# Earlier fourth pair of split buffers in a fused decoder layer, with one load buffer less and three small moves of work

## The chip, the cores and the metric

The kernel runs as one program on all 8 cores of a Trainium2 chip. Each core computes 128 of the 1024 tokens, and no core waits for another one. The metric is the device time of one execution in microseconds (us), that of the slowest core. Three runs of the kernel before took 1016.24 to 1017.0 us, with a median of 1016.54.

The engines of a core are TensorE (PE in the rows: matmuls; its weight loads are PEld), VectorE (DVE), ScalarE (ACT), GpSimd (POOL) and SyncE (SP), which here only issues transfers. Each engine runs its own list of instructions in order. They wait for each other by semaphores.

## The reference

One decoder layer in float32, with 1024 tokens of width 1024:

```
proj = x @ w_in                                  # q|k|v, RWKV-7 columns, gate_a|gate_b
A = causal differential attention(q, k, v), per-head RMS norm, @ w_da_proj
B = RWKV-7 time mixing (16 heads of 64, a recurrence over the tokens), @ w_rw_proj
mixed = sigmoid(gate_a) * A + sigmoid(gate_b) * B
x = layer_norm(alpha * x + mixed @ w_mix_out)
m = layer_norm(mem);  ck, cv = m @ w_ckv         # 256 memory tokens
x = layer_norm(alpha * x + softmax((x @ w_cq) ck^T / 16) cv @ w_co)
x = layer_norm(alpha * x + (silu(gate) * up) @ w_ffn_out)      # gate|up = x @ w_ffn_in, 2816 wide
```

## The kernel before

**Products in three matmuls.** A float32 product is computed from two rounded parts of each operand, `high` and `low`: high x high, high x low and low x high (`product`, lines 282 to 284). So each weight matrix goes through three stages for every *item* of 128 rows (128x1024 numbers, 512 KB): SP loads it into a raw buffer (line 252), ScalarE copies it to a `high` buffer with rounding (line 260), VectorE subtracts to get the `low` one (line 266), and TensorE uses both. The class `Split` keeps the list of all items. Three semaphores order the items: a raw buffer is loaded again when the low part of its last item is done; a pair of high and low buffers is written again when TensorE has used its last item (`used`).

**The buffers.** There are three split pairs. From an item on that is given to `Split` (`wide_from`) there is a fourth; in the kernel before this is the item `("cv", 2)`, in the last stage. The raw buffers of the late items are a ring of `WINDOW` = 10 (`late_raw`), to which the last stage adds `MORE` = 4 (`more_raw`) from the item `own_from` on.

**Three stages**, one block of instructions each, with a barrier between them. The attention stage (to about 270 us) begins with the projection of the values for all tokens: it runs over 8 slices k, and each has 8 tiles of 3 matmuls of 128x512. Before that TensorE runs three matmuls of zeros, one small matmul of the bias rows, which waits for a transfer (line 435), and five more matmuls of zeros (line 437); a float32 matmul of that size is two records in the profile.

The recurrence stage (to about 813 us) runs over 8 pairs of heads, each in 4 groups n. Every group is a fixed list of steps of the recurrence. Between them stand *slots*, 9 in a group, that hold other work: projections of the next pair, and for the last pair (i = `PAIRS`) the *late* items, in the order of the list `LATE`: `da` 0 to 7, `gate_a` 0 to 7, `gate_b` 0 to 7, `ck` 0 to 7, `rw` 0 to 3. Late item t has the slot `LATE_SLOT[t]`. TensorE multiplies it there, while ScalarE and VectorE split item t + 2 in the same slot (`late_step`). `late_step` also has the other work of the last pair: the moments and the norm of the memory rows (slots 11 to 15), and in slot 19 the multiplication of the attention branch by its gate (line 2000) with a memset. The step of the recurrence behind slots 0 and 1 of a group (line 2124, `turned_inverse`) is waited for by TensorE's `join32` (line 1388).

SP's own list is written out by hand in the recurrence stage: small transfers of the recurrence (`gather`, `scatter`), and between them batches of late items. `ASKED` = `FIRST` + `WINDOW` sets which item is the first one behind the load of the memory rows (`key_rows`, line 1063). At its end `prefetch` loads the items of the next stage up to `own_from`.

The own stage (to the end) computes the rest for the core's 128 tokens. Here `split_to(key)` on ScalarE and VectorE splits all items up to that key; between these calls stands the work on the activations, which are turned by TensorE and split as well (`turned_high`, line 2601, and `turned_low`, line 2694). `("mix", k)` are the weights of the output projection.

Of the kernel before, what the change touches and what calls it, by code (L numbers as in the profile page):

```python
# [21 lines left out]
P = 128  # L22
# [7 lines left out]
D = 1024  # L30
# [306 lines left out]
def attention_stage(nc, m, d, lora, weights):  # L337
    PS, cols, keep, xh, xl = m.PS, m.cols, m.keep, m.xh, m.xl
    GROUP = 4 * P
    with ExitStack() as ctx:  # L340
# [87 lines left out]
        def _(pe):  # L428
# [7 lines left out]
            for _ in range(5):  # L436
                mm(PS[:, 0, :], own_zero[:, 0:P], own_zero[:, 0:HALF], start=True, stop=True)
# [359 lines left out]
def recurrence_stage(nc, m, d, lora, weights):  # L797
# [16 lines left out]
    with ExitStack() as ctx:  # L814
# [67 lines left out]

        mem = weights.keys
# [980 lines left out]
        def _(dve):  # L1864
# [102 lines left out]
            def late_step(slot):  # L1967
# [23 lines left out]
                elif slot == 13:  # L1991
                    norm_memory(0)
                    dve.wait_ge(mem_normed, 1)
                    memory_moments(1)
                elif slot == 15:
                    norm_memory(1)
                elif slot == 19:
                    dve.wait_ge(late_out, 4)
                    attn = m.attn_out[:, :, :].rearrange("p a n -> p (a n)")
                    v.tensor_tensor(attn, sig[:, :], attn, ALU.mult).then_inc(merged, 1)  # L2000
                    dve.wait_ge(merged, 1)
                    v.memset(gate_up[0:UP_TOP, 1, :], 0.0)
                elif slot in (21, 29):
                    part = (21, 29).index(slot)
                    ks = slice(part * KT // 2, (part + 1) * KT // 2)
                    dve.wait_ge(mem_hi, part + 1)
                    v.tensor_tensor(weights.memT[1][:, ks, :], mem_scaled_to[part], weights.memT[0][:, ks, :],
                                    ALU.subtract).then_inc(mem_lo, 1)
# [245 lines left out]
class Weights:  # L2254
# [6 lines left out]
    WINDOW = KT + 2  # L2261
    MORE = 4

    def __init__(self, nc, ctx, sem, m, d):
# [60 lines left out]
        self.split = Split(nc, sem, items, raw_of, 3, whole, self.at["cv", 2])  # L2325
# [16 lines left out]
        self.split.raw[2:2 + self.WINDOW] = [raw[:, j, :] for j in range(self.WINDOW)]  # L2342

# [10 lines left out]
def own_stage(nc, m, d, stored, sem, weights, gate_b):  # L2354
# [7 lines left out]
    with ExitStack() as ctx:  # L2362
        def sb(name, shape, dt=F32):
            return ctx.enter_context(nc.sbuf_tensor(name, shape, dt))
# [6 lines left out]
        for part, buffers in (("high", split.high), ("low", split.low)):  # L2371
            buffers.append(sb("fourth_" + part, [P, D], F32R)[:, :])
# [203 lines left out]
        def _(act):  # L2576
# [4 lines left out]
            def split_to(key):  # L2581

                while todo[0] <= at[key]:
                    split.hi(act, todo[0])
                    todo[0] += 1
# [33 lines left out]
            split_to(("mix", 1))  # L2619
# [53 lines left out]
        def _(dve):  # L2673
# [47 lines left out]
            split_to(("mix", 1))  # L2721
# [127 lines left out]
```

## Time and profile before

| | |
|---|---|
| runs: median (lowest to highest) | 1016.54 us (1016.24 to 1017.0) |
| profiled execution: its own time; its span | 1018.45 us; 1016.9 us |
| spans of the eight cores | 1005.3 to 1016.9 us |
| mean granted clock of TensorE, cores | 0.983 to 0.990 of full |
| core 6: PE busy | 957.8 us (94%) |
| core 6: DVE, ACT, POOL busy | 576.4 (57%), 471.8 (46%), 266.4 us (26%) |
| moved by transfers in core 6 | 123.88 MB, mean 122 GB/s |

The span is the time from the first to the last instruction of a core. Busy TensorE time is of pipelined matmuls and not a measure of its peak. An idle stretch of an engine is shown with what ended it. The granted clock is the share of TensorE's 2.4 GHz that it was given in a stretch; it has two levels, 2.4 and 1.2 GHz.

### The profile page before, as it was taken

What the parts mean: (1) busy time and instruction counts of PE and PEld (TensorE: products, weight loads), DVE (VectorE), ACT (ScalarE), POOL (GpSimd) and SP (SyncE); (2) the same over time, 40 slices, a digit from 0 to 9 for tenths busy, and PEclk for the clock granted to TensorE, in tenths of its full rate; (3) what the DMA queues carried; (4) which work ended last, traced back from release to release, by engine and by line L of the source; (5) the groups of instructions that cost most, each with busy time, mean ns of one, the idle gap of its engine ahead of it and who ended that gap; (6) DMA issues with size and microseconds to landing.
All of it is one profiled execution on the core that took longest, in us unless ns stands there. A gap on an engine that the chain in (4) does not pass through costs nothing. (4 is left out here: it accounts for less than half of the span.)

```text
span 1016.9 us, 29788 instructions; the slowest of 8 cores (1005.3 to 1016.9 us)
## 1 busy us (share of the span) xinstructions
PE 957.8 (94%) x11180; PEld 726.9 (71%) x11180; DVE 576.4 (57%) x996; ACT 471.8 (46%) x747; POOL 266.4 (26%) x656
## 2 busy tenths in 40 slices
PE   7999999999999899999999999998889998889995
PEld 4888667787777667777777767766668777768884
DVE  3320155565353546555565746567764569579986
ACT  3220124343544526354544444454565355558774
POOL 0210000000005655555555555555530000000000
PEclk8999999999999989999999999999999999999998
DMA  7941241100254202222222222224876199859993
GB/s 188 197 125 42 72 114 43 43 22 21 50 128 103 56 13 42 49 43 50 46 50 46 51 47 49 48 59 136 296 237 212 43 275 343 292 155 313 308 335 131
DMA packets 142394, 123.88 MB, mean 122 GB/s; under 512 B 71552, under 2 KB 112272, under 8 KB 142256
## 3 DMA queue, kind: packets, MB, share of 16 engines
q1 hardware_dynamic: 122864, 109.60, 37.6%
q0 software_dynamic: 2064, 6.62, 3.0%
q10 hardware_dynamic: 17328, 5.77, 2.6%
q8 instruction: 93, 1.52, 0.7%
q14 instruction: 45, 0.37, 0.1%
HBM read 115.13 MB, written 6.83 MB: 120 GB/s over the span
## 5 line engine op out<-in xcount | busy, mean ns | idle before, releaser
L282 PE MATMUL PS<-x_high,high 128*128 128x512 f32 x400 | 176.6, 442 | 2.4 <-DVE low L266 2.4
L284 PE MATMUL PS<-x_high,low 128*128 128x512 f32 x400 | 157.9, 395 | 0.0
L283 PE MATMUL PS<-x_low,high 128*128 128x512 f32 x400 | 157.7, 394 | 0.0
L266 DVE TENSOR_TENSOR low<-late_raw,high 128x1024 fp32r<-128x1024 f32 (+1 forms) x91 | 109.2, 1210 | 47.3 <-ACT high L260 44.0
L2217 POOL TENSOR_TENSOR substitution_term<-blocks_inverted,blocks 64x15 f32<-64x15 f32 (+7 forms) x240 | 94.8, 395 | 90.9 <-DMA blocks<-maps_out 58.8
L260 ACT CAST high<-late_raw 128x1024 fp32r<-128x1024 f32 (+1 forms) x91 | 93.6, 1039 | 49.1 <-PE PS L284 32.8
L282 PEld LDWEIGHTS PS<-x_high,high 128*128 128x128 f32 x400 | 75.3, 188 | 46.1 <-issue 28.5
L2219 POOL TENSOR_TENSOR blocks_inverted<-blocks_inverted,substitution_term 64x15 f32<-64x15 f32 (+7 forms) x240 | 86.5, 360 | 34.4
L284 PEld LDWEIGHTS PS<-x_high,low 128*128 128x128 f32 x400 | 75.5, 189 | 17.5
L283 PEld LDWEIGHTS PS<-x_low,high 128*128 128x128 f32 x400 | 76.0, 190 | 10.1 <-issue 0.5
L282 PE MATMUL PS<-high,turned_high 128*128 128x512 f32 (+1 forms) x122 | 48.0, 394 | 7.3 <-DVE turned_low L2694 6.5
L2238 POOL TENSOR_TENSOR turned_inverse<-inverse_blocks_by_head,const_sb 128x128 f32<-128x128 f32 x64 | 31.0, 506 | 88.7 <-DMA inverse_blocks_by_head<-blocks_back 75.0
L2191 POOL MEMSET inverse<- 128x128 f32 x1 | 0.2, 204 | 203.5 <-POOLq L171 203.5
L282 PE MATMUL PS<-high,x_high 128*128 128x512 f32 x128 | 50.2, 392 | 0.0
L284 PE MATMUL PS<-high,x_low 128*128 128x512 f32 x128 | 49.8, 389 | 0.0
L283 PE MATMUL PS<-low,x_high 128*128 128x512 f32 x128 | 49.8, 389 | 0.0
L2081 DVE TENSOR_TENSOR joined<-PS,const_sb 128x128 f32<-128x128 f32 x64 | 18.5, 289 | 55.1 <-PE PS L1440 18.8
L284 PE MATMUL PS<-high,turned_low 128*128 128x512 f32 (+1 forms) x122 | 47.0, 385 | 0.0
L283 PE MATMUL PS<-low,turned_high 128*128 128x512 f32 (+1 forms) x122 | 47.0, 385 | 0.0
L1815 ACT COPY from_state_and_values<-PS 128x512 f32<-128x512 f32 x32 | 18.7, 585 | 49.0 <-PE PS L1419 43.5
L1808 ACT COPY a_and_values<-PS 128x256 f32<-128x256 f32 x32 | 11.8, 370 | 63.7 <-PE PS L1342 37.6
L266 DVE TENSOR_TENSOR low<-raw,high 128x1024 fp32r<-128x1024 f32 (+1 forms) x28 | 33.6, 1199 | 13.8 <-ACT high L260 13.7
(374 smaller groups left out, 2169.2 us busy)
## 6 DMA issues: line engine op xcount, KB each, us to landing
raw<-in_w_in SPq DMA_DIRECT2D x31, 512.0 KB, 5.2
late_raw<-in_w_ffn_in SPq DMA_DIRECT2D x30, 512.0 KB, 11.0
late_raw<-in_w_in SPq DMA_DIRECT2D x16, 512.0 KB, 11.4
late_raw<-in_w_ffn_out SPq DMA_DIRECT2D x16, 512.0 KB, 14.8
late_raw<-in_w_ckv SPq DMA_DIRECT2D x15, 512.0 KB, 9.1
extra_raw<-in_w_in SPq DMA_DIRECT2D x13, 512.0 KB, 5.8
more_raw<-in_w_ffn_in SPq DMA_DIRECT2D x10, 512.0 KB, 11.8
maps_out<-update_maps ACTq DMA_DIRECT2D x32, 128.0 KB, 3.4
```

The lines of the kernel that those rows point to most:

```text
L260: self.nc.scalar.copy(self.parts(n)[0], self.view(self.raw, self.raw_of[n], shape)).then_inc(self.hi_out, 1)
L266: self.nc.vector.tensor_tensor(low, self.view(self.raw, self.raw_of[n], shape), high, ALU.subtract).then_inc(self.lo_out, 1)
L282: mm(out, left[0], right[0], start=start, stop=False, skip_group_check=shared)
L283: mm(out, left[0], right[1], start=False, stop=False, skip_group_check=shared)
L284: return mm(out, left[1], right[0], start=False, stop=stop, skip_group_check=shared)
L1808: a.copy(rhs[:, ahead % 2, :, :, 0:CHUNK], quads(both(FRONT, 0, P))).then_inc(at_out, 1)
L1815: a.copy(QW[:, :, :, :].rearrange("p h l n -> p h (l n)"), both(CHAIN, 0, 2 * P)).then_inc(qw_out, 1)
L2081: return v.tensor_tensor(joined[:, :, :, :].rearrange("p h l n -> p h (l n)"), both(*at_level, 2 * ODD), m.half(H_LEVEL + level).unsqueeze ...
L2191: nc.gpsimd.memset(TC32[:, :, :, ODD:CHUNK], 0.0).then_inc(inverse_zeroed, 1)
L2217: chain.link(nc.gpsimd.tensor_tensor(part, inv[:, 0:c, j:j + 1].to_broadcast([CHUNK, c, n]), lt[:, j:j + 1, c:BLOCK].to_broadcast([CHUNK, ...
L2219: ins = nc.gpsimd.tensor_tensor(inv[:, 0:c, c:BLOCK], inv[:, 0:c, c:BLOCK], part, ALU.add)
L2238: ins = nc.gpsimd.tensor_tensor(TH[:, n % 2, cc, :, :].rearrange("p l (b i) -> p l b i", i=BLOCK), src.unsqueeze(2).to_broadcast([P, 2, NB ...
```

## The change

Five things are changed. The five matmuls of zeros behind the bias rows go. The fourth split pair exists from `LATE[10]` on, which is `("gate_a", 2)`: its high buffer takes the place of one of the ten late raw buffers, its low buffer lies on `values_prev`, which is free by then, and in the own stage it moves to a place of its own. `WINDOW` falls to 9 and `MORE` rises to 5, so the own stage still has 14 raw buffers, but `ASKED` and `own_from` come one item earlier. The gating of the attention branch goes from slot 19 to slot 20. In the own stage ScalarE and VectorE split `("mix", 1)` behind the turned activations and not ahead of them.

```
-            for _ in range(5):
-                mm(PS[:, 0, :], own_zero[:, 0:P], own_zero[:, 0:HALF], start=True, stop=True)
...
+        split.low.append(nc.alloc_sbuf_tensor_at("fourth_low", [P, D], F32R, offset=vprev_at)[:, :])
...
-                elif slot == 19:
+                elif slot == 20:
                     dve.wait_ge(late_out, 4)
                     attn = m.attn_out[:, :, :].rearrange("p a n -> p (a n)")
                     v.tensor_tensor(attn, sig[:, :], attn, ALU.mult).then_inc(merged, 1)
...
-    WINDOW = KT + 2
-    MORE = 4
+    WINDOW = KT + 1
+    MORE = 5
+    WIDE = 10
...
-        self.split = Split(nc, sem, items, raw_of, 3, whole, self.at["cv", 2])
+        self.split = Split(nc, sem, items, raw_of, 3, whole, self.at[self.LATE[self.WIDE]])
+        assert all(self.split.part_of[self.at["cv", k]] < 3 for k in range(2))
...
+        self.split.high.append(at_window("fourth_high", [P, D], F32R)[:, :])
...
-        for part, buffers in (("high", split.high), ("low", split.low)):
-            buffers.append(sb("fourth_" + part, [P, D], F32R)[:, :])
+        split.low[3] = sb("fourth_low2", [P, D], F32R)[:, :]
...
-            split_to(("mix", 1))
+            split_to(("mix", 0))
             split.wait_used(act, at["rw", KT - 1])
             turned_high(by_tile(pair(2)), 0)
...
-            split_to(("mix", 1))
+            split_to(("mix", 0))
             turned_low(by_tile(pair(2)), T_MIX)
```

VectorE's list, in the last pair around slots 19 and 20. `low<-late_raw,high` is the low part of an item, `attn_out<-sigmoid_decay` the gating, `turned_inverse` the step that TensorE's `join32` waits for. Before:

```order
L266 TENSOR_TENSOR low<-late_raw,high 128x1024 [waits o_high_ready] x2
L2000 TENSOR_TENSOR attn_out<-sigmoid_decay,attn_out 128x1024 [waits a_pad_in]
L2002 MEMSET gate_up 96x512 [waits a_own_in]
L2124 TENSOR_TENSOR turned_inverse<-PS,turned_inverse 128x8x16 [waits r_t_mm]
L2075 TENSOR_SCALAR state<-PS,chunk_end_decay 128x64 [waits r_news_mm]
L266 TENSOR_TENSOR low<-late_raw,high 128x1024 [waits o_high_ready]
L2081 TENSOR_TENSOR joined<-PS,const_sb 128x128 [waits r_x_mm,r_turn32_mm]
```

Now:

```order
L266 TENSOR_TENSOR fourth_low<-late_raw,fourth_high 128x1024 [waits o_high_ready]
L266 TENSOR_TENSOR low<-late_raw,high 128x1024 [waits o_high_ready]
L2123 TENSOR_TENSOR turned_inverse<-PS,turned_inverse 128x8x16 [waits r_t_mm]
L2074 TENSOR_SCALAR state<-PS,chunk_end_decay 128x64 [waits r_news_mm]
L266 TENSOR_TENSOR low<-late_raw,high 128x1024 [waits o_high_ready]
L1999 TENSOR_TENSOR attn_out<-sigmoid_decay,attn_out 128x1024 [waits a_pad_in]
L2001 MEMSET gate_up 96x512 [waits a_own_in]
L2080 TENSOR_TENSOR joined<-PS,const_sb 128x128 [waits r_x_mm,r_turn32_mm]
```

The gating and the memset stand behind the step, the state and one more low part, and still ahead of the join.

SP's list around the load of the memory rows (`key_rows`). `late_raw<-in_w_in` are the loads of `gate_a` and `gate_b`. Before:

```order
L1019 DMA inverse_blocks_by_chunk<-blocks_back 64x8x16
L252 DMA late_raw<-in_w_in 128x1024 x4
L1002 DMA blocks<-maps_out 64x16x16 [waits r_packed1]
L1063 DMA key_rows<-in_mem 128x2x1024
L252 DMA late_raw<-in_w_in 128x1024 [waits o_low_ready] x12
```

Now:

```order
L1018 DMA inverse_blocks_by_chunk<-blocks_back 64x8x16
L252 DMA late_raw<-in_w_in 128x1024 x3
L1001 DMA blocks<-maps_out 64x16x16 [waits r_packed1]
L1062 DMA key_rows<-in_mem 128x2x1024
L252 DMA late_raw<-in_w_in 128x1024 [waits o_low_ready] x13
```

One load, `gate_a` 3, has gone from the batch ahead of the memory rows to the one behind them, and it now waits for the low part of `da` 2. In the same way the load of `rw` 6 is no longer the last one of `prefetch`; it is the first one of the own stage.

VectorE's list in the own stage, from the merge of the two branches (`residual_sum<-lora,PS`, `attn_out<-attn_out,residual_sum`) to the split of the turned activations (`turned_low`). Before:

```order
L2720 TENSOR_TENSOR attn_out<-attn_out,residual_sum 128x512 [waits a_rel_mm]
L266 TENSOR_TENSOR low<-more_raw,high 128x1024 [waits o_high_ready] x2
L2694 TENSOR_TENSOR turned_low<-PS,turned_high 128x512 [waits a_lora_mixed] x2
L266 TENSOR_TENSOR fourth_low<-late_raw,fourth_high 128x1024 [waits o_high_ready]
L266 TENSOR_TENSOR low<-late_raw,high 128x1024 [waits o_high_ready] x3
```

Now:

```order
L2721 TENSOR_TENSOR attn_out<-attn_out,residual_sum 128x512 [waits a_rel_mm]
L266 TENSOR_TENSOR low<-more_raw,high 128x1024 [waits o_high_ready]
L2695 TENSOR_TENSOR turned_low<-PS,turned_high 128x512 [waits a_lora_mixed] x2
L266 TENSOR_TENSOR low<-more_raw,high 128x1024 [waits o_high_ready]
L266 TENSOR_TENSOR fourth_low<-late_raw,fourth_high 128x1024 [waits o_high_ready]
L266 TENSOR_TENSOR low<-late_raw,high 128x1024 [waits o_high_ready] x3
```

One low part, that of `mix` 1, has gone behind the two turned ones.

## Rows read from the trace of the kernel before

**Rows 1.** The page: its head.

```profile
span 1016.9 us, 29788 instructions; the slowest of 8 cores (1005.3 to 1016.9 us)
```

**Rows 2.** Waits of PE, 690 to 1017 us: total, times, longest us.

```profile
PE PS L282 <- DVE turned_low L2694: 6.5, 4, 2.2
```

**Rows 3.** Timeline of PE, 749 to 758: start, us, instruction, idle before.

```profile
753.21 0.46 PE L1388 MATMUL PS<-turned_inverse,update_maps 64*64 64x32 f32 x16 [3.36 <-DVE turned_inverse L2124]
```

**Rows 4.** Timeline of PE and its weight loads, 0 to 30 us.

```profile
11.94 6.67 PE L437 MATMUL PS<-attn_turned 128*128 128x512 f32 x10
...
17.58 0.19 PEld L437 LDWEIGHTS PS<-attn_turned 128*128 128x128 f32 x1 [0.24 <-issue]
18.01 0.19 PEld L282 LDWEIGHTS PS<-high,x_high 128*128 128x128 f32 x1 [0.24 <-issue]
...
19.15 0.39 PE L282 MATMUL PS<-high,x_high 128*128 128x512 f32 x1
...
29.37 0.39 PE L282 MATMUL PS<-high,x_high 128*128 128x512 f32 x1
```

**Rows 5.** Windows: length, busy of PE, PEld, DVE, ACT, POOL, PEclk, DMA share, GB/s.

```profile
16.00:17.00 1.00, 1.00 (x3) 0.38 (x2) 0.13 (x1) 0.00 (x0) 0.00 (x0) 0.89 1.02 367
...
750.00:755.00 5.00, 1.79 (x53) 1.70 (x54) 4.76 (x9) 2.30 (x3) 2.64 (x3) 0.85 0.76 151
755.00:760.00 5.00, 5.00 (x50) 3.85 (x50) 3.98 (x7) 1.54 (x3) 0.00 (x0) 0.81 1.05 350
```

**Rows 6.** Timeline of DVE, 0 to 30 us.

```profile
19.33 1.23 DVE L266 TENSOR_TENSOR low<-extra_raw,high 128x1024 fp32r<-128x1024 f32 x1 [3.20 <-ACT high L260]
```

**Rows 7.** Timeline of SP's queue, 640 to 830 us.

```profile
709.76 2.78 SPq L252 DMA_DIRECT2D late_raw<-in_w_in  x4
...
720.35 0.69 SPq L1063 DMA_DIRECT2D key_rows<-in_mem  x1
721.13 12.92 SPq L252 DMA_DIRECT2D late_raw<-in_w_in  x12
```

**Rows 8.** Timeline of ACT, 690 to 830 us.

```profile
729.28 1.05 ACT L260 CAST high<-late_raw 128x1024 fp32r<-128x1024 f32 x1 [3.46 <-DMA late_raw<-in_w_in]
```

**Rows 9.** Timeline of DVE, 705 to 742 us.

```profile
726.51 1.30 DVE L266 TENSOR_TENSOR low<-late_raw,high 128x1024 fp32r<-128x1024 f32 x1
727.76 1.29 DVE L1957 BATCH_NORM_STATS2 mem_stats<-key_rows 128x6 f32<-128x512 f32 x2
...
730.44 1.27 DVE L266 TENSOR_TENSOR low<-late_raw,high 128x1024 fp32r<-128x1024 f32 x1
732.43 1.23 DVE L266 TENSOR_TENSOR low<-late_raw,high 128x1024 fp32r<-128x1024 f32 x1 [0.71 <-ACT high L260]
```

**Rows 10.** Timeline of DVE, 734 to 760 us.

```profile
749.57 1.23 DVE L266 TENSOR_TENSOR low<-late_raw,high 128x1024 fp32r<-128x1024 f32 x1 [3.84 <-ACT high L260]
750.72 1.48 DVE L2000 TENSOR_TENSOR attn_out<-sigmoid_decay,attn_out 128x1024 f32<-128x1024 f32 x1
...
752.84 0.22 DVE L2124 TENSOR_TENSOR turned_inverse<-PS,turned_inverse 128x128 f32<-128x128 f32 x1
...
754.30 0.28 DVE L2081 TENSOR_TENSOR joined<-PS,const_sb 128x128 f32<-128x128 f32 x1
```

**Rows 11.** Timeline of DVE, 833 to 845 us.

```profile
837.09 2.35 DVE L266 TENSOR_TENSOR low<-more_raw,high 128x1024 fp32r<-128x1024 f32 x2
839.36 1.28 DVE L2694 TENSOR_TENSOR turned_low<-PS,turned_high 128x512 fp32r<-128x512 f32 x2
```

**Rows 12.** Timeline of PE, 834 to 842 us.

```profile
840.20 0.47 PE L282 MATMUL PS<-high,turned_high 128*128 128x512 f32 x1 [2.25 <-DVE turned_low L2694]
```

**Rows 13.** Timeline of ACT, 833 to 845 us.

```profile
837.44 1.19 ACT L2601 CAST turned_high<-PS 128x512 fp32r<-128x512 f32 x2 [3.47 <-PE PS L2478]
```

**Rows 14.** Transfers by line: count, KB each, median us from issue to landing.

```profile
more_raw<-in_w_rw_proj SPq DMA_DIRECT2D x1, 512.0 KB, 4.6
```

**Rows 15.** Waits of PE in core 5, 920 to 1017 us.

```profile
PE PS L282 <- DVE low L266: 3.3, 6, 0.9
```

## The prediction

> **What bounds the kernel now.** I read the page first, then the waits of TensorE, then the timelines of the four places that the diff touches. All rows are of core 6, the slowest, unless a group says otherwise. The span is 1016.9 us [rows 1], and TensorE is busy for 94% of it, so time is won only where TensorE stands still or does work that nobody needs. In the view of waits the reader is to see that after 690 us the longest single item is the wait for the split of activations (`turned_low`, 6.5 us in 4 pieces) [rows 2], and there is a pause of 3.36 us in one piece [rows 3]. Weights' splits on ScalarE and VectorE are elsewhere just ahead of TensorE. The sum is made against the profiled execution: 1018.45 us for a span of 1016.9, so 1.55 us lie around it. It is 1.91 us above the median of the runs (1016.54).
>
> **Part 1: five idle matmuls at the start go.** In before, TensorE runs them as ten records from 11.94 us, and the weights of the projection's first product are loaded at 18.01 [rows 4]. Both of its operands have been split long before. The pitch of two weight loads at the end of the series is 18.01 - 17.58 = 0.43 us a record [rows 4]; that is at full clock (2.4 GHz), since the granted clock has a mean of 0.89 in the slice 16 to 17 us [rows 5], so it rose from half at 16.2. Before that a record takes twice as long. Now the products start at 11.94, through the same half-clock time: (16.2 - 11.94) / 0.43 = 10 products are done at half clock. A product at full clock takes (29.37 - 19.15) / 45 = 0.227 us [rows 4], at half clock about the 0.43 that a record takes at full. The clock rises when it did, so what is saved is the idle work counted at full clock: ten records, 10 x 0.43 = 4.3 us. The other way round it is 4.5: in before the ten products would be done at 18.4 + 10 x 0.227 = 20.7, now at 16.2. Nothing behind it catches up: the first 48 products (two k slices) last until 16.2 + 38 x 0.227 = 24.8 us, and the third slice's weights, the latest operand on that path, are split from 19.33 for 1.23 us, to 20.56 [rows 6]. Everything later in the projection is released by TensorE's own progress, so it moves along. Bounds: 4.3 - 3.4 = 0.9 us, if the half-clock time stretched by the low stretch that this trace shows later (3.4 us at half clock, which cost 1.7 [rows 5]) and the products stalled for 1.7 more; and 4.5 above. I take 4.3, from the records themselves.
>
> The Trainium skill ("TensorE: Matmul & The Clock Gate", Part 1) says that the array runs at half clock by default and that activity releases it; by that rule the idle matmuls are there to spare the real ones the slow clock, and taking them out speaks against the change. By the row just named it does not: the array is as busy as before, with products in the idle records' place. Its measured start-to-start of 426.7 ns cold and 215.7 ns warm for 512 columns would make the ten products 4.27 us, an estimate from that page that leaves the sum as it is.
>
> **Part 2: nine load buffers in place of ten.** The order of SP's queue shows the place: the fourth load of gate A's weights (`gate_a` 3) moves from a batch issued at 709.76 to behind the load of `mem`, issued at 720.35; it becomes the first of the series at 721.13 [rows 7]. What took that place in before (`gate_a` 4) was waited for by ScalarE until 729.28, 3.46 us [rows 8]. In before VectorE makes the low part of `gate_a` 3 from 726.51 to 727.81 [rows 9], and TensorE uses it soon after. Now: high part at 729.3 for 1.05, low part for 1.30, ready at 731.7, which is 3.9 us late. Behind it VectorE has 2.63 us of unbroken work (memory moments among it, 1.29) before the next low part at 730.44 [rows 9], so the lateness is handed on to the next weights and from there to the joins that TensorE needs. Pauses of VectorE give part of it back: 0.71 us before the low part at 732.43 [rows 9]. Bounds: 0 (it lands in time) and 3.9 (nothing given back). I take 2.5: 3.9 less 0.7, and less another 0.7 for the rest of gate A's pauses and for the batch ahead of `mem`, which is one transfer shorter.
>
> The Trainium skill ("DMA: Bandwidth & Descriptors", the fixed cost and its fit) puts a transfer at 2.0 us and its bytes by 436 GB/s. For `mem` and this load together, 1.57 MB, that is 5.6 us as an estimate by the page, so the load would be there by 726.7 and the stall would be gone. The trace has 8.15 us from 721.13 to 729.28 for just these bytes, and that is used in the sum [rows 7, 8]; the page's rule stands among the rivals.
>
> **Part 3: the fourth split pair from the tenth late item on.** It lets ScalarE begin a high part one item earlier. It pays only where ScalarE waits for TensorE to free a pair *and* TensorE then waits for that split. In gate A's stretch ScalarE waits for the landing instead [rows 8], and after gate B the splits are ahead of TensorE. I take 0; bounds 0 and -1.0 (one high part of 1.05 us earlier).
>
> **Part 4: merging the attention gate one slot later.** VectorE runs a low part at 749.57, then the merge at 750.72 (1.48 us) and a memset, and only at 752.84 the update that TensorE waits for: the pause of 3.36 us [rows 3, 10]. With the merge one slot on, the update runs at 750.72, right behind the low part, 2.1 us sooner. VectorE's total up to the join at 754.30 is unchanged, so its later results come no sooner; TensorE, ahead by 2.1 us, has two weight items between and then meets them with little to spare. The granted clock falls behind this pause: means of 0.85 and 0.81 in the slices from 750 and from 755 us [rows 5] are 1.5 + 1.9 = 3.4 us at half (1.2 GHz), which costs TensorE 1.7 us. A shorter pause may spare that, but VectorE's unchanged results would cap the gain. I take -2.1; bounds 0 and -3.8 (with the clock).
>
> **Part 5: the second `mix` item's split behind the turned activations.** VectorE runs two low parts from 837.09 (2.35 us) and then the turned ones at 839.36; TensorE has waited 2.25 us when it starts at 840.20 [rows 11, 12]. With one low part ahead, the first turned part (half of 1.28 us) starts at 838.3 and TensorE at 839.0. Then the second item is late: ScalarE's turned high parts end at 838.6 [rows 13], the high part takes 1.05 and the low part 1.2, so it is ready at 841.0; before, TensorE came to it six products after 840.20, 841.6. Gain 0.6; bounds 0 and -1.2.
>
> **Part 6: one load moves behind the stage's barrier** (`rw` 6, now the first on the queue). Its like, first on that queue in before, landed 4.6 us after issue [rows 14]; SP's other loads come one later. It is hidden by the splits of cross values and of `rw` 4 and 5 that come first. I take 0; above, 2.7 us, the third of the 8.15 us that `mem` and one load took [rows 7, 8].
>
> **The sum**: -4.3 + 2.5 + 0 - 2.1 - 0.6 + 0 = -4.5 us. 1018.45 - 4.5 = 1013.95 for an execution like the profiled one; less 1.91, **1012.0 us**.
>
> **Rivals.**
> A. *The moved load lands in time.* For it: the page's fit; against: the 3.46 us wait that ScalarE spent on just that place of the queue. Then part 2 is 0: -7.0, 1009.5 us.
> B. *The late load is paid in full and its pause lowers the clock.* For it: the fall behind the pause of 3.36 us [rows 3, 5]; against: VectorE's pauses, and a stall that comes in several pieces. Part 2 is 3.9 + 1.7 = 5.6, the sum -1.4: 1015.1 us, no change.
> C. *The start gives little*, since products do not raise the clock as the idle matmuls did, or wait for operands: part 1 is 0.9, the sum -1.1: 1015.4 us.
> D. *Slower: transfers become the bound of the last stage.* The load behind the barrier puts every later one 2.7 us back; from the point where ScalarE waits for landings in `mix` and onwards, each one is felt. Core 5 shows what this looks like in the feed-forward part: TensorE waits 3.3 us there in 6 pieces [rows 15]. If the slowest core had that on top, with the 2.7 us, and B's 5.6: -4.3 + 5.6 - 2.1 - 0.6 + 2.7 + 3.3 = +4.6, 1021.1 us. It needs the buffers' loss to decide both places; against it, ScalarE in core 6 waits there mostly for VectorE and TensorE.
> The first part not doing what it says is in C; the fourth pair doing nothing is in the forecast.
>
> **How the numbers follow.** Forecast 0.48, A 0.18, B 0.16, C 0.10, D 0.08. A measurement of this kernel tells about 0.2% (2.0 us) from no change. Faster by more: the forecast's range is 1010 to 1014, all of it but a little, A whole, some of B and C: 0.75. Within 0.2%: most of B and C, 0.17. Slower: D, 0.08. The range from 1008.5 to 1015.8 takes in A, B and C and leaves out D and the far ends.
>
> **What would show it.** In the trace of after: the first product at 11.9 us and the one that stood at 29.37 4.3 us sooner; ScalarE's wait for `gate_a` 3 until about 729 less the shift, and TensorE's place in gate B only 1.8 us ahead (4.3 less 2.5); the pause at the update 1.2 to 1.3 us in place of 3.36; the first `mix` product after a wait of 1.0. It is wrong if the lead of 4.3 us is gone by 690 us, if the pause in gate A is absent (A) or over 5 us with the clock (B), or if ScalarE waits for landings from `mix` on (D).

## The result, and the profile after

The changed kernel takes 0.9888 of the time of the kernel before, with a 95% interval of 0.9857 to 0.9919: some 11 us less, 8 to 15 by the interval. The forecast of 4.5 us less has the right sign and less than half of the size. Set on the 1016.54 us of before, the ratio gives 1005.2 us (1002.0 to 1008.3), below the range of 1008.5 to 1015.8 that the prediction had given. The changed kernel's own median in this comparison is 1008.5, on the edge of that range, but only because the kernel before took some 1020 us in it and not 1016.54. A second comparison on another chip gave 0.9916 (0.9871 to 0.9961). In the profiled execution (1005.96 us) every core is shorter: the page's head has a span of 1004.4 us where [rows 1] has 1016.9, and core 6, which had been the slowest, went from 1016.9 to 1003.9.

```profile
span 1004.4 us, 29768 instructions; the slowest of 8 cores (991.8 to 1004.4 us)
```

The rows that answer to those of before are of core 6 again. At the start (timeline of PE: start, us, instruction, idle before) the first product stands at 11.13 us, and the first ones run at half clock: records are 0.43 us apart until 15.97, then 0.23.

```profile
9.76 1.43 PE L435 MATMUL PS<-pick_sb,rel 32*8 32x384 f32 x2 [3.17 <-DMA future_sb<-in_future]
11.13 0.80 PE L282 MATMUL PS<-high,x_high 128*128 128x512 f32 x1
...
15.56 0.57 PE L283 MATMUL PS<-low,x_high 128*128 128x512 f32 x1
15.97 0.40 PE L284 MATMUL PS<-high,x_low 128*128 128x512 f32 x1
16.21 0.40 PE L282 MATMUL PS<-high,x_high 128*128 128x512 f32 x1
```

In gate B, VectorE's update (L2123) stands right behind the low part and the merge (L1999) behind the next one; the pause of TensorE that was 3.36 us [rows 3] is 1.30. Two new short ones follow. First VectorE, then TensorE's idle rows of the stretch:

```profile
737.87 1.23 DVE L266 TENSOR_TENSOR low<-late_raw,high 128x1024 fp32r<-128x1024 f32 x1 [3.55 <-ACT high L260]
739.01 0.28 DVE L2123 TENSOR_TENSOR turned_inverse<-PS,turned_inverse 128x128 f32<-128x128 f32 x1
...
740.83 1.77 DVE L1999 TENSOR_TENSOR attn_out<-sigmoid_decay,attn_out 128x1024 f32<-128x1024 f32 x1
```

```profile
739.44 0.43 PE L1387 MATMUL PS<-turned_inverse,update_maps 64*64 64x32 f32 x16 [1.30 <-DVE turned_inverse L2123]
...
745.46 0.47 PE L282 MATMUL PS<-high,own_x_high 128*128 128x512 f32 x1 [0.59 <-DVE low L266]
747.73 0.47 PE L282 MATMUL PS<-fourth_high,own_x_high 128*128 128x512 f32 x1 [0.64 <-DVE fourth_low L266]
```

At `mix`, VectorE has one low part ahead of the turned ones, and TensorE waits 1.11 and then 0.36 us where it waited 2.25 in one piece [rows 12]:

```profile
824.13 1.22 DVE L266 TENSOR_TENSOR low<-more_raw,high 128x1024 fp32r<-128x1024 f32 x1
825.27 1.28 DVE L2695 TENSOR_TENSOR turned_low<-PS,turned_high 128x512 fp32r<-128x512 f32 x2
826.71 1.23 DVE L266 TENSOR_TENSOR low<-more_raw,high 128x1024 fp32r<-128x1024 f32 x1 [0.16 <-ACT high L260]
```

```profile
826.10 0.47 PE L282 MATMUL PS<-high,turned_high 128*128 128x512 f32 x1 [1.11 <-DVE turned_low L2695]
...
828.09 0.47 PE L282 MATMUL PS<-high,turned_high 128*128 128x512 f32 x1 [0.36 <-DVE low L266]
```

The buffer trade shows best in core 3. SP issues the load of `mem` at 705.07 and the moved one as the first of a series at 706.51. ScalarE waits for its landing 4.49 us, and TensorE 2.43 (in that order: SP's queue, ScalarE, TensorE). Cores 1, 5 and 7 have such a gap as well (2.31, 1.40 and 1.42 us). In cores 0, 2, 4 and 6, TensorE does not wait ahead of this product, though ScalarE does, by 0.17 to 1.48 us. The expectations below speak of three cores with a gap; core 7 is the fourth.

```profile
705.07 1.34 SPq L1062 DMA_DIRECT2D key_rows<-in_mem  x1
706.51 10.92 SPq L252 DMA_DIRECT2D late_raw<-in_w_in  x10
```

```profile
709.11 1.06 ACT L260 CAST fourth_high<-late_raw 128x1024 fp32r<-128x1024 f32 x1
714.66 1.05 ACT L260 CAST high<-late_raw 128x1024 fp32r<-128x1024 f32 x1 [4.49 <-DMA late_raw<-in_w_in]
```

```profile
717.18 0.47 PE L282 MATMUL PS<-high,own_x_high 128*128 128x512 f32 x1 [2.43 <-DVE low L266]
```

**How the runs are measured below.** The slowest of eight cores varies more between executions than most effects here are large. So beside the ratio each experiment has the *mean core*: for each core the mean of its spans over all runs beside those of before on the same chip, then the mean of the eight, with its standard error. In some executions the cores of one die run much of the time at a lower clock, so such executions are left out of the ratios, and the spans of cores with a mean clock under 0.98 out of the mean core. And each profile is cut into stretches between two fixed instructions of TensorE, named by where core 6 of before has them; the numbers are means over eight cores unless a sentence says otherwise. *Low clock* is the time in a stretch at 1.2 GHz; it mostly comes in pieces of 3.4 us, and each costs at most 1.7 (at `mix`, cores with one piece take 1.6 us longer than cores with none). "Without half its low clock" is a stretch less half of that time, what it would take at full clock.

### The profile page after: what moved, and what is told of

The parts are those of the page before. It is cut to its first block and busy times, and to the rows that moved or that the text cites. A ratio compares the mean times of both kernels' runs of the same rounds, so it can differ in the third digit from the quotient of the medians.

```text
span 1004.4 us, 29768 instructions; the slowest of 8 cores (991.8 to 1004.4 us)
## 1 busy us (share of the span) xinstructions
PE 948.6 (94%) x11170; PEld 721.2 (72%) x11170; DVE 574.8 (57%) x996; ACT 470.3 (47%) x747; POOL 268.5 (27%) x656
## 5 line engine op out<-in xcount | busy, mean ns | idle before, releaser
L266 DVE TENSOR_TENSOR low<-late_raw,high 128x1024 fp32r<-128x1024 f32 (+1 forms) x76 | 91.5, 1220 | 28.8 <-ACT high L260 26.7
L260 ACT CAST high<-late_raw 128x1024 fp32r<-128x1024 f32 (+1 forms) x76 | 77.5, 1037 | 34.2 <-PE PS L284 14.6
L2074 DVE TENSOR_SCALAR state<-PS,chunk_end_decay 128x64 f32<-128x64 f32 x120 | 33.6, 280 | 15.1 <-PE PS L1503 14.1
```

Of the source, the lines that this page charges most:

```text
L260: self.nc.scalar.copy(self.parts(n)[0], self.view(self.raw, self.raw_of[n], shape)).then_inc(self.hi_out, 1)
L266: self.nc.vector.tensor_tensor(low, self.view(self.raw, self.raw_of[n], shape), high, ALU.subtract).then_inc(self.lo_out, 1)
L2074: v.tensor_scalar(H[:, (c + 1) % 4, :], PS[:, STATE + cc, l * CHUNK:(l + 1) * CHUNK], chunk_end[:, i % 2, c:c + 1], None, ALU.mult).then_i ...
```

## The experiments

**1. Only the five idle matmuls gone.**

```
-            for _ in range(5):
-                mm(PS[:, 0, :], own_zero[:, 0:P], own_zero[:, 0:HALF], start=True, stop=True)
```

> The kernel before without the five idle matmuls, nothing else changed. Theory (the start is worth the idle records and something more): over the eight cores TensorE's work between 30 and 300 us stands 4.3 to 5.3 us earlier than before, that lead is kept or grows to some 8 us by 690 us as in the changed kernel, the pause ahead of the state update in the rwkv part stays at some 3.4 us with the clock low behind it, and the time is 5 to 8 us below before (ratio 0.992 to 0.995). Rival 1 (the prediction's own size): 4.3 us and no more, ratio 0.9958. Rival 2 (the growth of the lead between 300 and 690 us in the changed kernel is chance of one execution): the lead at 300 us is above 4.3 but does not grow, ratio 0.995. Rival 3 (the start gives little): 0.9 us, ratio 0.999.

Measured: ratio 0.9922 (0.9895 to 0.9949), mean core -6.0 +- 0.6 us. This kernel and the next are most of the change's gain. A fixed product of the first projection starts at 47.8 us in the mean of the four kernels with the five (48.3, 47.8, 47.6, 47.6) and at 43.35 in that of nine profiles without (42.6 to 43.7): 4.5 us. From 300 to 690 us the ones with the five take 382.7 us and the nine without 381.8, one execution differing from another by 1 to 2; so the growth of the lead to 8 us in the comparison of two traces was for the most part chance, and about 1 us of it is not excluded as real. Rival 3 is out. The start by itself has the size of rival 1 (4.5 us against 4.3); the mean core is 1.5 us below that, and only part of this is found in the stretch after 300 us.

**2. Only the merge in slot 20.**

```
-                elif slot == 19:
+                elif slot == 20:
```

> The kernel before with the merge of the attention gate in slot 20 in place of 19, nothing else changed. Theory (the pause and the low clock behind it go together): the wait of TensorE ahead of the update is 1.2 to 1.4 us in place of some 3.4, no core shows a granted clock of half between 735 and 765 us, and the time is 3.5 to 4.0 us below before (ratio 0.9960 to 0.9965). Rival 1 (the prediction's size): the pause shrinks, but VectorE's results, which come no sooner, cap the gain at 2.1 us, ratio 0.998. Rival 2: the clock falls there all the same, gain 0 to 1 us, ratio 0.999 to 1.000.

Measured: ratio 0.9959 (0.9942 to 0.9977), mean core -2.8 +- 0.6 us. The wait at the update is 1.3 to 1.6 us in all cores, and no core has a low clock in gate B. The 2.8 us lie between the theory's 3.5 and the 2.1 of rival 1, and do not decide between them; the stretch from 741 to 766 us does, and it is the finding of this study:

| kernels | stretch | cores with low clock | stretch without half its low clock |
|---|---|---|---|
| slot 19 (before, 1, 4, 8) | 25.65 us | 31 of 32 | 23.2 us |
| slot 20 (nine profiles) | 22.9 us | 7 of 72 | 22.8 us |

The pause that got 2.1 us shorter gave 0.4 us; the clock that stays up gave 2.3. The one core of 32 that had the pause and no low clock says the same by itself. In experiment 1 core 0 has a pause of 3.36 us, keeps its clock, and takes 23.5 us for the stretch; core 2 of the same execution falls twice and takes 27.2. The windows (length, busy of PE, PEld, DVE, ACT, POOL, PEclk, DMA share, GB/s) of core 0 and then of core 2:

```profile
core 0: us, PE busy (x) PEld busy (x) DVE busy (x) ACT busy (x) POOL busy (x), PEclk, DMA share, GB/s
735.00:740.00 5.00, 4.15 (x72) 3.31 (x75) 4.92 (x10) 1.06 (x1) 0.83 (x2) 1.00 1.00 372
740.00:745.00 5.00, 5.00 (x86) 4.03 (x86) 4.40 (x7) 2.96 (x5) 0.52 (x1) 1.00 0.94 243
```

```profile
core 2: us, PE busy (x) PEld busy (x) DVE busy (x) ACT busy (x) POOL busy (x), PEclk, DMA share, GB/s
735.00:740.00 5.00, 5.00 (x34) 3.94 (x33) 0.00 (x0) 1.00 (x3) 0.87 (x2) 0.66 0.44 53
740.00:745.00 5.00, 1.96 (x50) 1.42 (x51) 3.79 (x6) 3.70 (x4) 0.74 (x1) 1.00 0.91 248
745.00:750.00 5.00, 5.00 (x39) 3.71 (x34) 4.52 (x8) 1.04 (x1) 0.00 (x0) 0.66 1.00 322
```

Each 0.66 is 3.4 us at half clock. The reader is to see that the second one follows the slice in which TensorE is busy for only 1.96 us, and that in core 0 the same pause left no trace. What the shorter pause gave, TensorE pays back in the waits of 0.59 and 0.64 us shown above, as VectorE has no less to do. The table counts what happens in the stretch; from 766 to 834 us the clock is low in 13 of 32 cores with the merge in slot 19 and in 37 of 64 with it in slot 20 (experiment 10 left out), which takes 0.3 us longer. That may be part of the same low clock, only later, or chance.

**3. The three edits, old buffers** (run twice, on two chips), and **4. the buffers only.** The first is the kernel before with the diffs of 1 and 2 and

```
-            split_to(("mix", 1))
+            split_to(("mix", 0))
```

on both engines; the second is the changed kernel with these three undone.

> The kernel before with the five idle matmuls gone, the merge in slot 20 and the second mix item's split behind the turned activations; ten load buffers and three split pairs as before. Theory (the buffer trade costs a little: three of eight cores of the changed kernel stop 1.4 to 2.4 us for the fourth weights of gate A): this kernel is 0.5 to 1.5 us below the changed kernel, ratio to before 0.987 to 0.9885. Rival 1 (the prediction's size of the trade, 2.5 us): ratio 0.986 to 0.987. Rival 2 (the trade wins something elsewhere, for the load of mem comes one transfer earlier and the fourth pair lets splits run ahead): this kernel is slower than the changed one by 0.5 to 2 us, ratio 0.9895 to 0.991.

> The kernel with the three edits and the old buffers once more, beside the two above on one chip, as the base for the one with filled pauses and against the changed kernel's figures. Theory: mean core 9.0 to 10.0 us below before and ratio 0.989 to 0.992; in the gate A stretch, low clock taken out, 39.1 us (the buffer trade made it 40.3). Rival (the first run was a lucky one and the trade costs nothing): 7.8 to 8.5 us below before.

> The kernel before with nine load buffers and the fourth split pair from the tenth late item on, and none of the three other edits. Theory (small loss): TensorE stops 1.4 to 2.4 us for gate A's fourth weights in some cores, time 0.5 to 1.5 us above before, ratio 1.0005 to 1.0015. Rival 1 (prediction): 2.5 us above, ratio 1.0025. Rival 2 (the trade wins): ratio 0.998 to 0.9995.

Measured: the three edits 0.9904 (0.9878 to 0.9931), mean core -9.7 +- 0.8, and 0.9920 (0.9896 to 0.9944), -8.3 +- 0.7; the buffers alone 1.0024 (1.0005 to 1.0042), +1.1 +- 0.6. The ratios of the three edits and of the changed kernel cannot be told apart. The gate A stretch (700 to 741 us) can: 41.9 us in the four profiles that have the moved load, 40.1 in nine that have not. Six of the 32 cores with the moved load had a mean clock under 0.98; without them it is 41.5, with a standard error of 0.45. With half the low clock taken out this is 40.1 against 39.2. So the trade costs 1.4 +- 0.5 us: 0.9 by its wait, and 0.5 by the clock, which is low in 16 of 26 cores there against 32 of 72. That last difference may be chance.

**5. The changed kernel again, and 6. its fourth gate A load ahead of `mem`.**

```
-        ASKED_FIRST, ASKED, ASKED_NEXT = weights.FIRST + 3, weights.FIRST + weights.WINDOW, 24
+        ASKED_FIRST, ASKED, ASKED_NEXT = weights.FIRST + 3, weights.FIRST + weights.WINDOW + 1, 24
```

> The changed kernel itself, once more, beside the three below on one chip. If the parts add up as measured one by one on the mean of the eight cores (three edits -9.8 us, buffer trade +1.2 us), the mean core is some 8.7 us below before (1000.8 against 1009.5 us) and the ratio of the slowest cores is 0.990 to 0.992. If the trade costs nothing once the other edits are in: mean core 999.7, ratio 0.9885 to 0.9905. If it wins beside them: under 999 us.

> The changed kernel with the load of gate A's fourth weights moved back ahead of the load of mem: it still uses the ninth buffer's successor, so it waits for the low part of the third late item, which is made at some 692 us, before this batch is issued. Theory (the trade costs through this one late landing): no core has a gap of TensorE ahead of gate A's fourth weights, which was 1.4 to 2.4 us in three of eight cores of the changed kernel, and the mean core is 0.5 to 1.0 us below the changed kernel's. Rival 1 (the prediction's size, 2.5 us): 2.5 us below. Rival 2 (mem, now one transfer later again, makes ScalarE and VectorE as late at the place behind it, as in the kernel before): no difference, within 0.3 us. Rival 3: slower by 0.5 us or more, since the wait for the third item's low part holds SP's queue.

Measured: 0.9916 (0.9871 to 0.9961), mean core -7.75 +- 0.7, and 0.9911 (0.9878 to 0.9945), -8.9 +- 0.7. The parts measured one by one (-9.7 and +1.1) fit the changed kernel's -7.75. In the kernel with the early load the gate A stretch is 40.3 us, 39.5 without half its low clock, as in the kernels with ten buffers. In core 3 the batch ahead of `mem` has four transfers, and ScalarE takes the weights in question without a wait (its last row; SP's queue, then ScalarE):

```profile
701.47 3.21 SPq L252 DMA_DIRECT2D late_raw<-in_w_in  x4
...
707.32 3.40 SPq L1062 DMA_DIRECT2D key_rows<-in_mem  x1
```

```profile
717.14 1.05 ACT L260 CAST fourth_high<-late_raw 128x1024 fp32r<-128x1024 f32 x1
718.09 1.05 ACT L260 CAST high<-late_raw 128x1024 fp32r<-128x1024 f32 x1
```

What shows the cause, the late landing, is TensorE's gap ahead of these weights. With the moved load it is 0.7 to 5.0 us in 18 of 32 cores. With the early load it is absent in 8 of 8, and with ten buffers in 72 of 72. The stretch and the 1.1 +- 0.8 us between the two mean cores agree but would not show it alone.

**7. The changed kernel with the second mix split ahead again** (the diff of 3 taken back).

> The changed kernel with the second mix item's split ahead of the turned activations again, as before. Theory (what the stretch shows): TensorE's stretch from the cross values ahead of mix to the third mix item and a little on, which before spends from 820 to 845 us, takes 25.4 to 25.6 us in place of 23.9, and the mean core is 1.0 to 1.6 us above the changed kernel's, less what a low clock at 865 us that the changed kernel has and this one may not have gives back. Rival 1 (the prediction's size): 0.6 us above. Rival 2: no difference, since what comes first is paid for later.

Measured: 0.9923 (0.9891 to 0.9956), mean core -7.5 +- 0.7: 0.25 +- 0.8 us above the changed kernel, nearest to rival 2, and rival 1's 0.6 is not excluded. The stretches say why:

| kernels | mix, 834 to 859 us | cores low there | 859 to 925 us | cores low there |
|---|---|---|---|---|
| split ahead (before, 1, 2, 4, 8) | 26.2 us | 25 of 40 | 64.9 us | 10 of 40 |
| split behind (after, both of 3) | 24.7 us | 0 of 24 | 65.85 us | 20 of 24 |

At `mix` 1.5 us are won: 0.45 by the pause (25.13 against 24.68 us in cores with a full clock), the rest by the clock. But a core whose clock has not fallen at `mix` mostly has it fall later, and 0.9 us are lost there. This experiment's own profile, which the table leaves out, agrees: low clock at `mix` in 6 of 8 cores, behind it in 3 of 8.

**8. The five idle matmuls cut to 64 columns.**

```
-                mm(PS[:, 0, :], own_zero[:, 0:P], own_zero[:, 0:HALF], start=True, stop=True)
+                mm(PS[:, 0, 0:64], own_zero[:, 0:P], own_zero[:, 0:64], start=True, stop=True)
```

> The kernel before with its five idle matmuls cut from 512 to 64 columns: the number of instructions on TensorE stays, their time all but goes. It writes 64 columns of a bank that is not read before it is written anew. Theory (the time of the idle matmuls is what counts): TensorE's work at 300 us stands 3.9 to 4.7 us earlier than before, the mean core is some 5 us lower. If the growth of the lead between 300 and 690 us (about 2 us in the three kernels without the five) comes from the instructions' places in the program, TensorE's stretch that before spends from 500 to 540 us stays at 39.8 us or more here, as in all kernels with the five, in place of 39.4 as in all without, and the lead at 690 us is 2 us less than that of the kernel with none. If it comes from the earlier start itself, that stretch is 39.4 here too.

Measured: 0.9979 (0.9944 to 1.0013), mean core -3.8 +- 0.8. The fixed product starts at 44.95 us, 2.9 sooner than with the full ones, less than the 3.9 to 4.7 of the theory, and 1.6 later than with none, for ten records are not free even when short; the timeline of PE in core 6 has them at 2.22 us together, where [rows 4] has 6.67:

```profile
10.54 2.22 PE L437 MATMUL PS<-attn_turned 128*128 128x64 f32 x10
12.52 0.77 PE L282 MATMUL PS<-high,x_high 128*128 128x512 f32 x1
```

The stretch from 500 to 540 us takes 39.8 us, as in the kernels with the five (39.8 to 40.0), against 39.4 to 39.6 without. This speaks for the instructions' places, by 0.35 us; from 300 to 690 us the kernel takes 382.0, between the two groups, which settles nothing.

**9. The kernel before, two pauses filled with idle matmuls.**

```
+                if n == 29:
+                    for j in range(6):
+                        mm(PS[half_of(1 - j % 2), F_BANK[0], 0:256], m.c(C_HSUM)[half_of(j % 2), half_of(1 - j % 2)],
+                           m.const[half_of(j % 2), 0:256], start=False, stop=False, skip_group_check=True)
                 if back:
                     join32(n)
...
+            keep_array_busy(nc, m, 0, 2)
             stream("mix", actT, 0, ready=turned_parts(T_MIX))
```

> The kernel before, with idle matmuls in two of TensorE's pauses and nothing else: six that add zeros (64 x 64 weights, 256 columns) ahead of the update that waits 3.36 us in gate B, and two of 512 columns behind the transposes ahead of the first mix product, where it waits 2.25. No result comes sooner or later by them. Theory (what the low clock costs is most of what parts 4 and 5 of the change won): the clock is low in none or few of the cores between 741 and 766 us and at 834 to 838 us, in place of 31 of 32 and 20 of 32 cores in the kernels with these pauses; the gate B stretch takes 23.2 us in place of 25.6, the mix stretch 25.1 in place of 26.2, and the mean core is some 3.5 us below before, which is as much as the merge one slot later alone gave and half of the mix edit's gain. Rival 1 (the pauses' length is what counts, as the prediction summed it): no gain, within 0.5 us. Rival 2 (64 x 64 weights are too little work to hold the clock): gate B's stretch stays at 25.6, only the mix stretch gains.

Measured: 0.9977 (0.9951 to 1.0004), mean core -1.6 +- 0.6. At `mix` the filling does what it should: 25.2 us, low clock in 0 of 8 cores in place of 25 of 40, and no work done sooner. But the next stretch is 66.3 us with the clock low in 8 of 8. Windows of core 4: full where the others fell, and low 40 us on.

```profile
824.00:829.00 5.00, 5.00 (x23) 4.10 (x23) 4.70 (x5) 2.98 (x4) 0.00 (x0) 1.00 1.02 392
829.00:834.00 5.00, 5.00 (x24) 4.14 (x23) 4.46 (x5) 3.45 (x4) 0.00 (x0) 1.00 1.02 370
870.00:875.00 5.00, 4.66 (x29) 4.47 (x28) 0.00 (x0) 0.32 (x2) 0.00 (x0) 0.71 0.01 4
```

In gate B the small matmuls helped in part: 24.9 us in place of 25.6, low clock in 5 of 8 cores. They filled only a part of the pause: in core 6 the six last from 740.90 to 742.41 us, and then TensorE still waits 2.45 us. Over the cores 1.7 to 2.5 us of pause are left, in place of 3.1 to 3.6. So this says nothing on rival 2, whether such small matmuls hold the clock. By the stretches the gains of 0.7 and 1.0 us are mostly given back, 1.3 us, by the next one, which leaves 0.4: over the whole kernel that is rival 1's size and not the theory's 3.5, while the mean core's -1.6 +- 0.6 lies between. What is shown is the place: at `mix` the clock alone is worth 1.0 us, with no work done sooner.

**10. The three edits and seven filled pauses; 11. five of them.** In both there is one `keep_array_busy` each ahead of the streams `da`, `mix`, `cq` and `co` and of the turned probabilities; in 10 also

```
+            keep_array_busy(nc, m, 4, 2)
             mm(PS[:, 2, :], m.c(C_HMEAN), flat, start=True, stop=True).then_inc(mean_mm, 1)
```

> The kernel with the three edits and the old buffers, and with idle matmuls of 512 columns in seven pauses left after 680 us: one each ahead of the first product of the attention projection, of mix, of the cross query, of the cross output and of the turned probabilities, and two ahead of the own stage's first matmul. Theory (any pause of 1.1 to 1.85 us is often followed by 3.4 us at half clock in the traces so far, at 685, 795, 865, 875 and 893 us): most of these low stretches go, two to three in each core, and the mean core is 2 to 4 us below the kernel with the three edits alone (997 against 999.7). Rival 1: they only move to the next pause, and the gain is under 1 us. Rival 2: the idle matmuls outlast some pause and delay what follows, slower by up to 2 us.

> The kernel of the seven filled pauses without the two idle matmuls ahead of the own stage: five remain, one each ahead of the first product of the attention projection, of mix, of the cross query and of the cross output, and ahead of the turned probabilities. Theory: the own stage's stretch is back at 66.3 us where the clock is not low (68.0 with the two, whose results were awaited), the late stretch stays at 64.6 us in all cores with no low clock (65.9 with the three edits alone), and the mean core is 1 to 1.5 us below the kernel with the three edits alone, 9.5 to 10.5 us below before, ratio 0.989 to 0.991: below both kernels. Rival (the clock falls elsewhere in their place): the late stretch is 64.6, but the mean core is no lower than that of the three edits, 8.3 to 9.5 us below before.

Measured: 10 has 0.9946 (0.9916 to 0.9975), mean core -8.0 +- 0.6; 11 has 0.9903 (0.9878 to 0.9929), mean core -11.0 +- 0.9. In 10 the stretch from 859 to 925 us is 64.6 us with no low clock in any core, 1.2 below the three edits alone, and it is given back in the own stage, 68.0 us against 66.3 in cores with a full clock. So the 2 to 4 us of the theory were not reached. The timeline of PE in core 0 of 10 shows it: the idle row ahead of these matmuls names TensorE's own sequencer, not a result. A matmul cannot fill this pause, it only queues behind it, and the two put off the matmul whose result VectorE waits for.

```profile
799.34 1.96 PE L291 MATMUL PS<-const_sb 128*128 128x512 f32 x4 [1.84 <-PEq L171]
801.13 1.02 PE L2491 MATMUL PS<-mix_out,const_sb 128*128 128x512 f32 x2
```

Without the two the own stage is back at 66.3 us (full clock), and from 859 to 925 us it is 64.9, with low clock in 2 of 8 cores. By the mean core number 11 is the lowest of the study: 1.3 and 2.7 us further below its own before than the two runs of the three edits (each +- 1.2), 3.2 +- 1.1 further than the changed kernel. These were measured on different chips, where the kernel before itself differs by up to 4.5 us, so the order is likely and not shown. In the ratio of slowest cores none of these differences can be told.

## Why the prediction was right in sign and too small

**Part 1, idle matmuls: right.** Forecast 4.3 us, bound 4.5; measured 4.5 at the start. The clock rose when it had risen before: at 15.5 us in before and 14.9 in after, in the mean of the eight cores. Products had taken the idle records' place. By the Trainium skill ("TensorE: Matmul & The Clock Gate", Part 1) the array is at half clock by default and activity releases it; the trace agrees, and it shows that products do that as well as idle matmuls. Another 1 us may lie between 300 and 690 us; it was not in the sum, and its cause is open.

**Part 2, nine load buffers: right mechanism, term too large.** Forecast +2.5; measured +0.9 by the wait and +1.4 with the low clock. Two steps failed. The working took the lateness of core 6 in one execution, 3.9 us, for that of all cores; after the change the gap is 1.4 to 2.4 us in four cores of eight and absent in four, core 6 among them, so a landing time varies by more than the term. And it took VectorE's lateness for TensorE's ("TensorE uses it soon after"). In before the low part of `gate_a` 3 ends at 727.81 us [rows 9], and the timeline of PE in core 6 has its first product at 729.21:

```profile
729.21 0.39 PE L282 MATMUL PS<-high,own_x_high 128*128 128x512 f32 x1
```

These 1.4 us of slack stand in all eight cores of before (1.39 to 2.43), and a late landing must use them up before TensorE waits. In core 3 of after ScalarE's 4.49 us became 2.43. Experiment 6 shows that the order of the two loads is the cause. The fit that the prediction took from the Trainium skill ("DMA: Bandwidth & Descriptors", Anatomy of one DMA) is stated there for transfers that GpSimd issues, and these are SP's. By it the load would have been in time, and TensorE waited in four of eight cores.

**Parts 3 and 6: nothing seen**, as forecast; neither was tried alone.

**Part 4, the merge: right sum, wrong reason.** Forecast -2.1, all of it the pause, and nothing for the clock, though the same paragraph had priced the 3.4 us at half clock at 1.7. Measured: the pause did shrink by 2.06 us, but VectorE's unchanged work took all but 0.4 of it back, which is the cap that the text named; and the clock, in 31 of 32 cores low there before and in 7 of 72 after, gave 2.3. In all -2.7. The step that failed is the choice between the two: the cap was set against the clock's gain, while it only limits the pause's. That -2.1 came close to -2.7 is luck, as nearly all of the sum stood on the wrong one of the two.

**Part 5, the mix split: pause right, clock left out.** Forecast -0.6; the pause gave 0.45. The clock gave 1.0 more on the spot, beyond the bound of -1.2, and 0.9 went again between 859 and 925 us. Net -0.6 by the stretches, by chance the number of the forecast; experiment 7 found 0.25 +- 0.8.

**The sum.** By stretches: -4.5 (start), -1.0 (300 to 690, uncertain), +1.4 (gate A), -2.7 (gate B), +0.3 (766 to 834), -1.5 (`mix`), +0.9 (behind it): -7.1 us for the mean core, against a measured -7.75 +- 0.7. Of the 2.6 us between this and the forecast's -4.5, the moved load is 1.1 us, the merge 0.6, the start 0.2 and the stretch after 300 us 1.0; 0.3 of the opposite sign is the stretch from 766 to 834. The rest of the way to 11 us is not explained: 11 us is a ratio of slowest cores, whose interval reaches down to 8 us. In the two profiled executions core 6 became 13.0 us shorter, but there the core 6 of before had 10.2 us of low clock near 354 us and that of after 3.4, which is 3.4 us by chance.

**The rivals.** A is out for cores 1, 3, 5 and 7, and holds in the others; B's low clock behind the late load is at most 0.5 us in the mean, and its full price is not seen. C is out, as the clock rose in time. D is out as well: from 859 to 925 us a core whose clock does not fall there takes 64.6 us in every kernel that has such cores (those with a mean clock under 0.98 left out), with nine load buffers as with ten, and from 925 us to the end, where core 5 had its waits [rows 15], the means are 82.1 and 82.2 us.

## What to carry to other kernels

Price a pause of TensorE twice: what it lasts, of which a busy engine behind it may take all but a little back, and what the clock behind it costs, 1.7 us for each 3.4 us at half clock in these traces, with the share of cores that have it. Check with the following stretch whether a clock that no longer falls here falls further on instead. Check also what lies between the late operand and its use: 1.4 us of slack took a third of the lateness here. And before a wait is priced for the kernel, look at it in all cores: one core's landing time is one throw.

## What the runs showed that was not expected

- Low clock moves. With the pause at `mix` filled or shortened, the share of cores that are low between 859 and 925 us went from 10 of 40 to 28 of 32 (the three profiles of the table and experiment 9), and only filling the pauses there too brought it down, to 0 of 8 and 2 of 8.
- The same 3.36 us pause left the clock up in one core and was followed by 3.4 us at half clock in others, up to 10.2 us in the stretch. By pauses at these two places: 3.0 to 3.9 us, low clock in 31 of 32 cores; 2.25 us, in 25 of 40; 1.3 to 1.9 us, in 7 of 72; 1.11 us, in 0 of 24.
- Ten short records of a matmul of 64 columns with weights of 128x128 took 2.22 us at half clock in core 6, and held the first product back by 1.6 us in the mean: short is far from free.
- One core's span varies between executions by some 4.7 us (standard deviation), about as much as the largest single effect here. The mean of eight cores over all runs has a standard error of 0.6 to 0.9 us against before, while the interval of the slowest core's ratio is 4 to 9 us wide.
